# Weight units 96 to 147 loaded in pairs of 2 MB by a kernel for a hybrid attention and retention block

## The chip, the cores and the metric

The kernel runs on all 8 cores of one Trainium2 chip. The metric is the device time of one execution on the slowest core, in microseconds; "before" is the median of three runs, 503.66 us (502.16 to 505.54).

## What is computed

One layer of a chunk-causal encoder block on 256 tokens of width 2048, all in float32 (the reference, cut):

```
h = _rmsnorm(x, norm_w)
aq, ak, av, az, rq, rk, rv, rz, ga, gr = _split_cols(h @ w_in)
o_a = _window_attention(aq, ak, av, q_norm_w, k_norm_w, sinks)    # 32 heads, 4 key heads, window 128
o_r = _retention(rq, rk, rv, ret_gn_w)                            # 8 heads, chunks of 64
y_a = (o_a * silu(az)) @ w_br_attn
y_r = (o_r * silu(rz)) @ w_br_ret
merged = sigmoid(ga) * y_a + sigmoid(gr) * y_r
out = x + merged @ w_out
```

There are few tokens and many weights: each core computes one chunk of 64 tokens for one half of the output's columns, and for that it reads nearly all the weights once, from DRAM into SBUF.

## The kernel before

**The units.** The weights of one core stand in DRAM as 156 units of 1 MB in the order of use: each is 128 partitions x 2048 float32, so a row of a partition is 8 KB. `UNITS` names them. "Deep" units (0 to 3, then 16, 25, ... 79; 12 in all) hold the key, value and retention key projections, which need all 256 tokens: ScalarE and VectorE split them in two parts (`split_hi`, L357, and `split_lo`, L486), and TensorE takes three products for each (L774 to L776). "Wide" units (all others, 144) need only the core's own 64 tokens and are multiplied as they are, by `wide_products` (L817, L822) and, for the last eight (148 to 155, the `w_out` units), by `out_products` (L847). Units 96 to 147 are all wide: the last gate projections, the attention branch's output projection (operand `gaT`), the retention values (`uT`, L817) and the retention branch's output projection (`grT`).

**The ring.** `w_raw` has 8 slots (`RING`); unit u lies in slot u % 8. Only SyncE issues loads, in `load_unit` (L302 to L318), one after the other in the order of units on one queue. Before each it waits, in order, for two things: that the unit that lay in the slot, u-8, was consumed (`wide_done` counts wide units that TensorE has finished, `deep_lo` the split parts), and that unit u-3 has landed (`IN_FLIGHT` = 3; a semaphore `raw_loaded` per slot, which each landing raises by 16). So three units are queued after each issue. The last unit, 155, goes in four parts of 256 KB with semaphores of their own, `last_loaded`.

**TensorE's order** is written out by hand in one loop over the units. After certain units it does smaller things: transposes (L744), attention scores, and, after 16 of the units 85 to 113, one of the 16 groups of products for `uT` (L940 to L942). Each unit waits for its own `raw_loaded`. Two accumulators, `wide_acc`, take turns every 8 units; VectorE or ScalarE frees one while the other fills. At the end `merged` is transposed after unit 149 for use from unit 150 on. VectorE and ScalarE walk the same list of units and do their parts at the same points.

Lines that the prediction speaks of: L310 and L313 in `load_unit` (SyncE's wait and the load), L318 (the last unit's parts), L337 (the store), L817, L822 and L847 (wide products), L940 to L942 (products for `uT`).

## Time and profile before

| | us |
|---|---|
| median of 3 runs | 503.66 (502.16 to 505.54) |
| the profiled execution's own time | 503.78 |
| span of its slowest core, 2 (first to last instruction) | 502.0 |
| spans of all 8 cores | 496.5 to 502.0 |
| TensorE busy in the span | 396.6 (79%) |
| moved by DMA in the span | 166.54 MB, mean 332 GB/s |

The profile is of one execution, on its slowest core unless another is named. Busy times are sums of instruction times and say nothing about who waits for whom; that is in the chain of waits (followed back from the last instruction) and in the view of waits. The windows give the busy time of each engine in a stretch, the granted clock of TensorE as a share of 2.4 GHz (PEclk; its lower level, 1.2 GHz, is 0.5), the DMA share (mean busy share of the core's 16 DMA engines) and what they moved.

### The profile page before, as it was taken

To read this page: it belongs to the slowest core of one execution; us is meant where nothing else is said; L and a number is where in the kernel's file an instruction comes from. 1 tells how busy PE (TensorE), PEld (TensorE's weight loads), DVE (VectorE), ACT (ScalarE), POOL (GpSimd) and SP (SyncE) were. 2 spreads that over 40 slices of the span, in tenths; PEclk is the share of its full clock that TensorE was granted. 3 is DMA by queue.
4 is the path that set the end of the run, shared out by engine and by line. 5 is a ranking of instruction groups with operands and counts; after the bars stand their busy time and mean duration, and the time that the engine had idled before them with its cause. 6 is when DMAs were issued, how large, how long until landed. Compare 5 with 4: busy or idle time off the path is not lost.

```text
span 502.0 us, 4632 instructions; the slowest of 8 cores (496.5 to 502.0 us)
## 1 busy us (share of the span) xinstructions
PE 396.6 (79%) x1952; PEld 182.6 (36%) x1952; DVE 97.0 (19%) x176; ACT 71.9 (14%) x116; POOL 1.4 (0%) x6
## 2 busy tenths in 40 slices
PE   3589778899968977696959999998876676756676
PEld 2353242554515342342515534333323343212143
DVE  1654413442013110101004401011010021210100
ACT  1641210452021210101013211000010000000000
POOL 0000000000000000000000000000000000000000
PEclk9989989899997999898998999999999999999998
DMA  8999999999999999999999999999999999999995
GB/s 199 336 345 338 340 346 338 329 332 337 349 339 349 341 321 345 336 343 337 347 345 322 337 336 348 344 345 347 324 338 339 341 345 341 349 333 334 337 338 181
DMA packets 24068, 166.54 MB, mean 332 GB/s; under 512 B 2864, under 2 KB 3248, under 8 KB 4080
## 3 DMA queue, kind: packets, MB, share of 16 engines
q1 hardware_dynamic: 23984, 166.25, 98.1%
q8 instruction: 15, 0.25, 0.2%
q14 instruction: 5, 0.04, 0.0%
q0 software_dynamic: 64, 0.00, 0.0%
HBM read 165.98 MB, written 0.26 MB: 331 GB/s over the span
## 4 chain that ended last, share of the span: by engine, by line
DMA 84%; PE 13%; DVE 1%; SPq 1%; issue 1%; ACT 0%
DMA w_raw<-stream 81%; PE wide_acc L822 6%; DMA w_raw<-w_out 4%; PE wide_acc L847 1%; PE deep_acc L774 1%; PE deep_acc L776 1%; PE deep_acc L775 1%; PE deep_acc L940 1%; PE mis L926 1%; PE deep_acc L941 1%; PE deep_acc L942 1%; DVE w_lo L486 0%; ACT w_hi L357 0%; PE mis L744 0%; SPq L310 0%
## 5 line engine op out<-in xcount | busy, mean ns | idle before, releaser
L822 PE MATMUL wide_acc<-w_raw,hT_own 128*64 128x512 f32 x704 | 164.0, 605 | 16.8 <-DMA w_raw<-stream 16.8
L822 PEld LDWEIGHTS wide_acc<-w_raw,hT_own 128*64 128x64 f32 x704 | 46.3, 137 | 113.8 <-issue 80.6
L774 PE MATMUL deep_acc<-w_hi,hT_hi 128*128 128x512 f32 x80 | 38.7, 484 | 28.5 <-DVE w_lo L486 28.5
L486 DVE TENSOR_TENSOR w_lo<-w_raw,w_hi 128x1024 fp32r<-128x1024 f32 x24 | 28.5, 1222 | 125.4 <-ACT w_hi L357 125.3
L822 PE MATMUL wide_acc<-w_raw,grT 128*64 128x512 f32 x128 | 31.0, 604 | 18.0 <-DMA w_raw<-stream 17.9
L817 PE MATMUL wide_acc<-w_raw,uT 128*64 128x256 f32 x256 | 31.2, 385 | 17.5 <-DMA w_raw<-stream 17.5
L776 PE MATMUL deep_acc<-w_hi,hT_lo 128*128 128x512 f32 x80 | 36.9, 461 | 0.0
L775 PE MATMUL deep_acc<-w_lo,hT_hi 128*128 128x512 f32 x80 | 36.8, 460 | 0.0
L822 PE MATMUL wide_acc<-w_raw,gaT 128*64 128x512 f32 x128 | 31.0, 605 | 6.6 <-DMA w_raw<-stream 6.6
L357 ACT ACTIVATE w_hi<-w_raw 128x1024 fp32r<-128x1024 f32 x24 | 24.2, 1048 | 69.6 <-DMA w_raw<-stream 65.4
L774 PEld LDWEIGHTS deep_acc<-w_hi,hT_hi 128*128 128x128 f32 x80 | 18.4, 230 | 41.4 <-DVE w_lo L486 19.8
L817 PEld LDWEIGHTS wide_acc<-w_raw,uT 128*64 128x64 f32 x256 | 17.4, 136 | 31.5 <-DMA w_raw<-stream 21.4
L822 PEld LDWEIGHTS wide_acc<-w_raw,grT 128*64 128x64 f32 x128 | 8.0, 136 | 39.2 <-DMA w_raw<-stream 24.9
L847 PE MATMUL wide_acc<-w_raw,mT 128*64 128x256 f32 x128 | 16.8, 415 | 5.6 <-DMA w_raw<-w_out 5.6
L776 PEld LDWEIGHTS deep_acc<-w_hi,hT_lo 128*128 128x128 f32 x80 | 18.4, 230 | 4.7
L775 PEld LDWEIGHTS deep_acc<-w_lo,hT_hi 128*128 128x128 f32 x80 | 18.6, 233 | 4.0
L680 DVE TENSOR_SCALAR uT<-deep_acc,vec 128x512 f32<-128x512 f32 x8 | 6.0, 751 | 69.5 <-PE deep_acc L942 69.5
L822 PEld LDWEIGHTS wide_acc<-w_raw,gaT 128*64 128x64 f32 x128 | 7.8, 136 | 25.8 <-DMA w_raw<-stream 15.2
L847 PEld LDWEIGHTS wide_acc<-w_raw,mT 128*64 128x64 f32 x128 | 10.2, 147 | 12.0 <-issue 4.6
L940 PE MATMUL deep_acc<-aT_hi,x_hi 128*128 128x512 f32 x32 | 14.3, 447 | 0.0
L466 ACT ACTIVATE uT<-deep_acc,vec 128x512 f32<-128x512 f32 x8 | 5.5, 688 | 59.0 <-PE deep_acc L942 59.0
L744 PE MATMUL mis<-tab,x_s 128*128 128x128 f32 x32 | 6.6, 357 | 8.3 <-DMA tab<-tables 6.1
(126 smaller groups left out, 198.4 us busy)
## 6 DMA issues: line engine op xcount, KB each, us to landing
w_raw<-stream SPq DMA_DIRECT2D x148, 1024.0 KB, 9.2
w_raw<-w_out SPq DMA_DIRECT2D x7, 1024.0 KB, 9.5
x_s<-x SPq DMA_DIRECT2D x2, 512.0 KB, 6.0
x_s<-x SPq DMA_DIRECT2D x1, 1024.0 KB, 12.1
w_raw<-w_out SPq DMA_DIRECT2D x4, 256.0 KB, 7.4
out<-out_s SPq DMA_DIRECT2D x2, 128.0 KB, 4.1
tab<-tables SPq DMA_DIRECT2D x1, 146.0 KB, 4.9
decay_s<-decay SPq DMA_DIRECT2D x1, 128.0 KB, 9.9
```

The source lines that it names most:

```text
L357: nc.scalar.activation(w_hi[:, s % W_SLOTS].rearrange("p k n -> p (k n)"), w_raw[:, u % RING, e * WIDE_KT * NB:(e + 1) * WIDE_KT * NB], AC ...
L466: nc.scalar.activation(uT[:, c, :], deep_acc[0][:, :], ACT.Copy, scale=vec[:, V_NORM + c:V_NORM + c + 1]).then_inc(uT_ready[0], 1)
L486: nc.vector.tensor_tensor(w_lo[:, s % W_SLOTS].rearrange("p k n -> p (k n)"), w_raw[:, u % RING, e * WIDE_KT * NB:(e + 1) * WIDE_KT * NB], ...
L680: nc.vector.tensor_scalar(uT[:, c, :], deep_acc[1][:, :], vec[:, V_NORM + c:V_NORM + c + 1], None, ALU.mult).then_inc(uT_ready[1], 1)
L744: return nc.tensor.transpose(dst, src, ident)
L774: nc.tensor.matmul(dst, hT_hi[:, kt, toks], hi, start=(kt == 0), stop=False)
L775: nc.tensor.matmul(dst, hT_hi[:, kt, toks], lo, start=False, stop=False)
L776: ins = nc.tensor.matmul(dst, hT_lo[:, kt, toks], hi, start=False, stop=(kt == KT - 1))
L817: ins = nc.tensor.matmul(acc[a * CHUNK:(a + 1) * CHUNK, cols], uT[:, kt, h * CHUNK:(h + 1) * CHUNK], w[:, k, a, cols], start=(first and i ...
L822: ins = nc.tensor.matmul(acc[a * CHUNK:(a + 1) * CHUNK, :], own_cols(pair, kt), w[:, k, a, :], start=first, stop=last)
L847: ins = nc.tensor.matmul(acc[a * CHUNK:(a + 1) * CHUNK, 0:OUT_NB], own_cols(W_OUT, kt), w[:, k, a, :], start=False, stop=(kt == KT - 1))
L940: nc.tensor.matmul(dst, x_hi[:, t, cols], aT_hi[:, t, :], start=(t == 0), stop=False)
```

## The change

Units are loaded by a plan, `LOAD_PLAN`: up to unit 95 one by one, units 96 to 147 in pairs, 148 to 155 one by one again. A pair is one transfer of 2 MB: 128 rows of 16 KB, into two neighbouring slots. In DRAM the two units of a pair are interleaved by partition, so that each row's 16 KB lie together and the pair is one contiguous piece; this is done on the host (`by_load`), outside the timed program. A pair raises the semaphore of its first slot alone, by 16; `LANDED` holds for each unit which semaphore and which count say that it has landed.

Before a pair u, u+1 SyncE waits that both u-8 and u-7 were consumed, and that unit u+1-4 has landed. For a single unit nothing changes: u-8 consumed, u-3 landed.

```
+LOAD_PLAN = ((96, 1), (148, 2), (156, 1))
...
+LOADS = []
+for _until, _count in LOAD_PLAN:
+    LOADS += [(u, _count) for u in range(sum(c for _, c in LOADS), _until, _count)]
...
+for _first, _count in LOADS:
+    _loads_of_slot[_first % RING] += 1
+    for _i in range(_count):
+        LANDED[_first + _i] = (_first % RING, 16 * _loads_of_slot[_first % RING])
...
+        def wait_landed(engine, u):
+
+            slot, count = LANDED[u]
+            engine.wait_ge(raw_loaded[slot], count)
...
-            def load_unit(u):
-
-                if u >= RING:
-                    kind, n = UNITS[u - RING]
+            def load_units(u, count):
+
+                for v in range(max(u, RING), u + count):
+                    kind, n = UNITS[v - RING]
...
-                if u >= IN_FLIGHT:
-                    landed = u - IN_FLIGHT
-                    sp.wait_ge(raw_loaded[landed % RING], 16 * (landed // RING + 1))
-                src = stream[u] if u < len(UNITS) - OUT_UNITS else w_out[u - (len(UNITS) - OUT_UNITS)]
+                landed = u + count - 1 - max(IN_FLIGHT, 2 * count)
+                if landed >= 0:
+                    wait_landed(sp, landed)
+                flat, start = (stream, u) if u < len(UNITS) - OUT_UNITS else (w_out, u - (len(UNITS) - OUT_UNITS))
+                src = flat[start * P:(start + count) * P, :].rearrange("(p c) e -> p (c e)", c=count)
+                slots = slice(u % RING, u % RING + count)
                 if u < LAST:
-                    sp.dma_start(w_raw[:, u % RING, :], src).then_inc(raw_loaded[u % RING], 16)
+                    dst = w_raw[:, slots, :].rearrange("p c e -> p (c e)")
+                    sp.dma_start(dst, src).then_inc(raw_loaded[u % RING], 16)
...
+def by_load(units, first_unit):
...
+            load = units[first - first_unit:first - first_unit + count]
+            rows.append(load.transpose(1, 0, 2).reshape(count * P, UNIT_ELEMS))
+    return np.concatenate(rows)
```

ScalarE's `split_hi` and TensorE's `wide_products` and `out_products` call `wait_landed` in place of their own wait. No compute instruction is added, removed or moved; the loads on SyncE go from 155 whole ones to 129.

SyncE's queue where the single loads end: before, these are units 95 to 100, each 2048 elements a row.

```order
L313 DMA w_raw<-stream 128x2048 [waits raw_loaded4,wide_done]
L313 DMA w_raw<-stream 128x2048 [waits raw_loaded5,wide_done]
L313 DMA w_raw<-stream 128x2048 [waits raw_loaded6,wide_done]
L313 DMA w_raw<-stream 128x2048 [waits raw_loaded7,wide_done]
L313 DMA w_raw<-stream 128x2048 [waits raw_loaded0,wide_done]
L313 DMA w_raw<-stream 128x2048 [waits raw_loaded1,wide_done]
```

The same place now: unit 95, then the pairs 96/97, 98/99, 100/101 and 102/103.

```order
L333 DMA w_raw<-stream 128x2048 [waits raw_loaded4,wide_done]
L333 DMA w_raw<-stream 128x4096 [waits raw_loaded5,wide_done]
L333 DMA w_raw<-stream 128x4096 [waits raw_loaded7,wide_done]
L333 DMA w_raw<-stream 128x4096 [waits raw_loaded0,wide_done]
L333 DMA w_raw<-stream 128x4096 [waits raw_loaded2,wide_done]
```

The first pair waits for unit 93 (slot 5), the second for 95 (slot 7), and from there each waits for the landing of the last pair but one.

SyncE's queue where the pairs end: before, units 146 to 152.

```order
L313 DMA w_raw<-stream 128x2048 [waits raw_loaded7,wide_done]
L313 DMA w_raw<-stream 128x2048 [waits raw_loaded0,wide_done]
L313 DMA w_raw<-w_out 128x2048 [waits raw_loaded1,wide_done]
L313 DMA w_raw<-w_out 128x2048 [waits raw_loaded2,wide_done]
L313 DMA w_raw<-w_out 128x2048 [waits raw_loaded3,wide_done]
L313 DMA w_raw<-w_out 128x2048 [waits raw_loaded4,wide_done]
L313 DMA w_raw<-w_out 128x2048 [waits raw_loaded5,wide_done]
```

Now: the pairs 144/145 and 146/147, then units 148 to 152.

```order
L333 DMA w_raw<-stream 128x4096 [waits raw_loaded4,wide_done]
L333 DMA w_raw<-stream 128x4096 [waits raw_loaded6,wide_done]
L333 DMA w_raw<-w_out 128x2048 [waits raw_loaded0,wide_done]
L333 DMA w_raw<-w_out 128x2048 [waits raw_loaded2,wide_done] x2
L333 DMA w_raw<-w_out 128x2048 [waits raw_loaded4,wide_done]
L333 DMA w_raw<-w_out 128x2048 [waits raw_loaded5,wide_done]
```

Unit 148 waits for the pair 144/145 (slot 0), and 149 and 150 both wait for slot 2, which is the pair 146/147.

TensorE's queue at the first units of the retention values: before, units 116 to 118, each with the semaphore of its own slot.

```order
L817 MATMUL wide_acc<-w_raw,uT 64x256 [waits uT_odd_ready,raw_loaded4,uT_even_ready,wide_free1]
L817 MATMUL wide_acc<-w_raw,uT 64x256 x7
L817 MATMUL wide_acc<-w_raw,uT 64x256 [waits raw_loaded5]
L817 MATMUL wide_acc<-w_raw,uT 64x256 x7
L817 MATMUL wide_acc<-w_raw,uT 64x256 [waits raw_loaded6]
```

Now:

```order
L837 MATMUL wide_acc<-w_raw,uT 64x256 [waits uT_odd_ready,raw_loaded4,uT_even_ready,wide_free1]
L837 MATMUL wide_acc<-w_raw,uT 64x256 x7
L837 MATMUL wide_acc<-w_raw,uT 64x256 [waits raw_loaded4]
L837 MATMUL wide_acc<-w_raw,uT 64x256 x7
L837 MATMUL wide_acc<-w_raw,uT 64x256 [waits raw_loaded6]
```

The order of matmuls is the same; both units of a pair wait for one semaphore, which is raised when the whole pair has landed.

## Rows read from the trace of the kernel before

**Rows 1.** The page's head and its second part: 40 slices of the span

```profile
span 502.0 us, 4632 instructions; the slowest of 8 cores (496.5 to 502.0 us)
PE 396.6 (79%) x1952; PEld 182.6 (36%) x1952; DVE 97.0 (19%) x176; ACT 71.9 (14%) x116; POOL 1.4 (0%) x6
...
DMA  8999999999999999999999999999999999999995
GB/s 199 336 345 338 340 346 338 329 332 337 349 339 349 341 321 345 336 343 337 347 345 322 337 336 348 344 345 347 324 338 339 341 345 341 349 333 334 337 338 181
DMA packets 24068, 166.54 MB, mean 332 GB/s; under 512 B 2864, under 2 KB 3248, under 8 KB 4080
```

**Rows 2.** The chain that ended last, share of the span by engine, line

```profile
DMA 84%; PE 13%; DVE 1%; SPq 1%; issue 1%; ACT 0%
DMA w_raw<-stream 81%; PE wide_acc L822 6%; DMA w_raw<-w_out 4%; PE wide_acc L847 1%; PE deep_acc L774 1%; PE deep_acc L776 1%; PE deep_acc L775 1%; PE deep_acc L940 1%; PE mis L926 1%; PE deep_acc L941 1%; PE deep_acc L942 1%; DVE w_lo L486 0%; ACT w_hi L357 0%; PE mis L744 0%; SPq L310 0%
```

**Rows 3.** DMA view of 330 to 472 us: 40 slices, the queue, the loads

```profile
GB/s 342 344 355 344 337 365 325 335 309 339 323 346 328 358 335 325 348 337 346 330 360 344 339 325 355 355 323 332 328 385 344 325 355 330 328 330 328 337 337 342
DMA packets 6613, 48.19 MB, mean 339 GB/s; under 512 B 735, under 2 KB 735, under 8 KB 735
...
q1 hardware_dynamic: 6608, 48.11, 99.9%
...
w_raw<-stream SPq DMA_DIRECT2D x43, 1024.0 KB, 9.3
```

**Rows 4.** SyncE's waits in total (us, times, longest), and L313's issues

```profile
SPq L310 <- DMA w_raw<-stream: 387.1, 143, 3.8
...
SPq L313 <- PE wide_acc L822: 1.6, 6, 0.3
```

```profile
L313 SPq DMA_DIRECT2D w_raw<-stream x148: 327/328/442, 2.6 to 463.3; - x148
```

**Rows 5.** Windows by stage: busy us of each engine, PEclk, DMA share, GB/s

```profile
314.00:390.00 76.00, 63.12 (x294) 24.98 (x292) 5.89 (x8) 5.41 (x7) 0.00 (x0) 1.00 1.00 340
390.00:472.00 82.00, 53.72 (x322) 21.36 (x318) 9.74 (x32) 1.00 (x3) 0.00 (x0) 1.00 1.00 340
```

**Rows 6.** Timeline of TensorE, two units of the retention values

```profile
376.84 1.95 PE L817 MATMUL wide_acc<-w_raw,uT 128*64 128x256 f32 x16 [1.02 <-DMA w_raw<-stream]
379.96 1.95 PE L817 MATMUL wide_acc<-w_raw,uT 128*64 128x256 f32 x16 [1.18 <-DMA w_raw<-stream]
```

**Rows 7.** Timeline of core 0 from 340 us: TensorE and SyncE

```profile
340.82 0.55 PE L940 MATMUL deep_acc<-aT_hi,x_hi 128*128 128x512 f32 x1
...
341.20 19.17 SPq L313 DMA_DIRECT2D w_raw<-stream  x7
...
342.61 4.43 PE L822 MATMUL wide_acc<-w_raw,gaT 128*64 128x512 f32 x16
...
348.77 4.43 PE L822 MATMUL wide_acc<-w_raw,gaT 128*64 128x512 f32 x16
```

**Rows 8.** Window of core 0, columns as in rows 5

```profile
311.00:390.00 79.00, 79.00 (x310) 32.62 (x308) 7.27 (x10) 6.09 (x8) 0.00 (x0) 0.81 1.00 335
```

**Rows 9.** Core 5: timeline of TensorE, and windows around it

```profile
406.88 5.45 PE L817 MATMUL wide_acc<-w_raw,uT 128*64 128x256 f32 x32 [1.97 <-DMA w_raw<-stream]
```

```profile
407.00:411.00 4.00, 4.00 (x24) 2.03 (x26) 0.00 (x0) 0.00 (x0) 0.00 (x0) 0.60 1.00 358
411.00:415.00 4.00, 3.80 (x32) 2.10 (x28) 0.69 (x1) 0.00 (x0) 0.00 (x0) 0.97 0.97 305
```

**Rows 10.** The chain's last pieces in order of time, and windows at the end

```profile
463.33 9.89 DMA w_raw<-stream
...
482.38 9.88 DMA w_raw<-w_out
...
492.31 7.11 PE wide_acc L847 x48
```

```profile
493.00:494.00 1.00, 1.00 (x8) 0.60 (x6) 0.00 (x0) 0.00 (x0) 0.00 (x0) 0.50 0.83 293
...
495.00:496.00 1.00, 1.00 (x6) 0.49 (x5) 0.00 (x0) 0.00 (x0) 0.00 (x0) 0.50 0.59 216
496.00:497.00 1.00, 1.00 (x10) 0.68 (x8) 0.00 (x0) 0.00 (x0) 0.00 (x0) 0.81 0.10 39
```

**Rows 11.** Spans and mean granted clocks of the fastest and the slowest core

```profile
core 1: 496.5 us, clock 0.866
core 2: 502.0 us, clock 0.966
```

More of the change, by code:

```diff
@@ L79 @@
 IN_FLIGHT = 3
+LOAD_PLAN = ((96, 1), (148, 2), (156, 1))
 W_SLOTS = 2
 UNIT_ELEMS = DEEP_KT * NB
+LOADS = []
+for _until, _count in LOAD_PLAN:
+    LOADS += [(u, _count) for u in range(sum(c for _, c in LOADS), _until, _count)]
+assert sum(c for _, c in LOADS) == len(UNITS)
+LANDED = {}
+_loads_of_slot = [0] * RING
+for _first, _count in LOADS:
+    _loads_of_slot[_first % RING] += 1
+    for _i in range(_count):
+        LANDED[_first + _i] = (_first % RING, 16 * _loads_of_slot[_first % RING])
 T_IDENT, T_DIST, T_SLOPE, T_ZETA = 0, P, 2 * P, 2 * P + LH
@@ L325, in _ @@
             sp.dma_start(x_s[:, 1, halves[1]], x[P:SEQ, halves[1]]).then_inc(x_loaded[1], 16)
-            for u in range(DEEP_UNITS):
-                load_unit(u)
+            for first, count in LOADS[:DEEP_UNITS]:
+                load_units(first, count)
             sp.dma_start(x_s[:, 0, :], x[0:P, :]).then_inc(x_loaded[2], 16)
-            for u in range(DEEP_UNITS, len(UNITS)):
-                load_unit(u)
-                if u == Q_T_AT:
+            for first, count in LOADS[DEEP_UNITS:]:
+                load_units(first, count)
+                if first <= Q_T_AT < first + count:
                     sp.dma_start(decay_s[OWN, :], decay).then_inc(decay_loaded, 16)
@@ L351, in split_hi @@
                 u = UNITS.index(("deep", n))
-                act.wait_ge(raw_loaded[u % RING], 16 * (u // RING + 1))
+                wait_landed(act, u)
                 for e in range(2):
@@ L804, in wide_products @@
                     pe.wait_ge(grT_ready, c // 4 + 1)
-                pe.wait_ge(raw_loaded[u % RING], 16 * (u // RING + 1))
+                wait_landed(pe, u)
                 w = w_raw[:, u % RING, :].rearrange("p (k a n) -> p k a n", k=WIDE_KT, a=2)
@@ L839, in out_products @@
                 if u < LAST:
-                    pe.wait_ge(raw_loaded[u % RING], 16 * (u // RING + 1))
+                    wait_landed(pe, u)
                 w = w_raw[:, u % RING, :].rearrange("p (k a n) -> p k a n", k=OUT_KT, a=2)
@@ L1007, in weight_stream @@
     by_kind = {"wide": np.concatenate(wide), "deep": np.concatenate(deep)}
-    return np.stack([by_kind[kind][n] for kind, n in UNITS[:-OUT_UNITS]])
+    return by_load(np.stack([by_kind[kind][n] for kind, n in UNITS[:-OUT_UNITS]]), 0)
+def by_load(units, first_unit):
+    import numpy as np
+    rows = []
+    for first, count in LOADS:
+        if first_unit <= first < first_unit + len(units):
+            load = units[first - first_unit:first - first_unit + count]
+            rows.append(load.transpose(1, 0, 2).reshape(count * P, UNIT_ELEMS))
+    return np.concatenate(rows)
 def out_stream(w_out, half):
     w = w_out[:, half * HALF:(half + 1) * HALF].reshape(2, OUT_STEPS, 2, P, 2, OUT_PARTS, OUT_NB)
-    return w.transpose(5, 1, 3, 0, 2, 4, 6).reshape(OUT_UNITS, P, UNIT_ELEMS)
+    units = w.transpose(5, 1, 3, 0, 2, 4, 6).reshape(OUT_UNITS, P, UNIT_ELEMS)
+    return by_load(units, len(UNITS) - OUT_UNITS)
 def build_program(bacc):
@@ L1023, in build_program @@
     x = given("x", (SEQ, D))
-    stream = given("stream", (len(UNITS) - OUT_UNITS, P, UNIT_ELEMS))
-    w_out = given("w_out", (OUT_UNITS, P, UNIT_ELEMS))
+    stream = given("stream", ((len(UNITS) - OUT_UNITS) * P, UNIT_ELEMS))
+    w_out = given("w_out", (OUT_UNITS * P, UNIT_ELEMS))
     vectors, tables, decay = given("vectors", (P, V_COLS)), given("tables", (P, T_COLS)), given("decay", (CHUNK, RET_COLS))
```

## The prediction

> **What bounds the kernel now.** I read the page of the profile from the top. Its first two parts [rows 1] show TensorE busy 79% of the 502.0 us, every other compute engine far less, and in all forty slices but the first and the last the DMA engines at 90% or more, moving 321 to 349 GB/s. 166.54 MB pass in one execution, so the time is nearly bytes over rate. The chain of waits [rows 2] says the same: 84% of the span is a DMA on its way, 81% of it weights, and TensorE has 13%.
>
> Next, is the rate limited by how transfers are issued or by what the engines can pull? Narrowed to 330 to 472 us, the DMA view [rows 3] has the queue busy 99.9% at a mean of 339 GB/s, so 0.1% of 142 us, 0.14 us, is without a packet. One load takes 9.3 us from issue to landing, and three are queued, so one unit passes every 3.1 us; 1.049 MB at 340 GB/s is 3.08 us. The waits of the load queue [rows 4] show what SyncE waits for: 387.1 us in 143 waits for a landing, and only 1.6 us in six waits for TensorE to free a slot. The queue never runs dry, and the slots hardly ever hold it.
>
> Where the pairs lie: the last weight load that is no `w_out` unit, 147, is issued at 463.3 us [rows 4] and lands 9.89 us later in the chain [rows 10], at 473.2; 51 units of 3.1 us earlier, near 315, unit 96 lands. In the windows by stage [rows 5] the core there moves 340 GB/s at a DMA share of 1.00, and TensorE is busy 63 of 76 us and then 54 of 82 us. A unit there costs TensorE 1.95 us and then it waits 1 to 1.2 us for the next [rows 6].
>
> **The change part by part.**
>
> *Fewer, larger transfers.* 52 single loads become 26 pairs: 52 x 1.049 = 54.5 MB, at 340 GB/s 160.4 us. SyncE's own work halves, but that is hidden: it spends these microseconds waiting. What could be won at the seam between transfers is first the time in which an engine has no packet: 0.14 us in 142 [rows 3], half of it -0.1 us. The rest would have to come from the rate while busy, and no row of before has rows of 16 KB. I bound it from both sides by the forty bins of 3.55 us in rows 3: the ten fastest have a mean of 358 GB/s, the ten slowest 324. At 358 the 54.5 MB take 152.3 us (-8.1 us), at 324 168.3 us (+7.9 us). Bytes, source order and destination are the same, both cores of each pair keep reading, and the share is already 1.00, so I take the mean rate itself: 0.0 us.
>
> *How much is queued.* A single load waits for the landing of unit u-3, a pair for that of its own u-3 as well (u + 1 - 4). So at each issue two units are still queued, as before, 6.2 us of work; right after it there are four, not three. Nothing shrinks, so no engine runs dry: 0.0 us.
>
> *Free slots.* A pair needs the slots of u-8 and u-7, both, at the landing of u-3. TensorE may therefore be four units late (12.3 us) before SyncE waits for it, where a single load allows five. On core 2 it waits for its units [rows 6], so it is not behind. The tight case is cores 0 and 1: core 0 has a clock of 0.81 with TensorE busy 79.00 of 79.00 us [rows 8]. There SyncE issues the seven loads 108 to 114 from 341.20 us on, and TensorE starts on unit 102 at 342.61 and on 104 at 348.77 [rows 7]. The pair 108 needs unit 101, which ended just before the 0.55 us product at 340.82: a fraction of a microsecond to spare; and two units plus one product (342.61 to 348.77) take it 6.16 us, the pace of the loads (2 x 3.08). Any late slot would delay one issue by perhaps 1 us while 6.2 us are queued: 0.0 us, and it is paid only if lateness passes some 3 us. From unit 116 on TensorE gains 1 us a unit.
>
> *TensorE starts two units at once.* The first of a pair starts 3.1 us later than now, the second where it started before plus 1.95 us. Behind TensorE in the same order stand the products for uT, the transposes and the accumulators' readers on VectorE and ScalarE. All of them move with it by at most 3.1 us, and whatever reads them is pairs away; the last, the transpose of `merged` after unit 149, comes 6.2 us after 147 lands, and 147 then ends 3.9 us after landing in place of 2.0, with two VectorE operations to go. The load stream waits for none of it: 0.0 us.
>
> *The clock.* TensorE's idle gaps grow from 1.2 us every 3.1 to some 2.3 us every 6.2 (6.17 - 2 x 1.95). Core 5 shows what one such gap does [rows 9]: after 1.97 us idle it ran with a granted clock of 0.60 over 407 to 411 us (part of it at the 1.2 GHz level), two units took 5.45 us in place of 3.9, then it was back at 0.97, and DMA stayed at 1.00. So I expect such falls in many pairs and pay nothing: 5.45 is below 6.17. The Trainium skill, "TensorE: Matmul & The Clock Gate", section "HAM oscillation — how this bites in real kernels", says that matmuls in bursts with DMA waits between them start every burst at the lower clock; by that rule TensorE's busy time rises in all pairs, and core 5 agrees for its one gap.
>
> *Back to single loads.* Units 149 and 150 both wait for slot 2, that is for the whole pair 146/147. When it lands only unit 148 is queued, 3.1 us, where before it was two units. An engine that is ahead can run dry before 149's first rows reach it. At the end of the stream, where nothing follows, the share falls to 0.83, 0.59 and 0.10 within some three microseconds [rows 10]: engines stand 2 us or so apart. The cost lies between 0 and 3.1 us (the lost unit of queue); since most engines still have 1 to 3 us of work, I take +0.5 us, once.
>
> *The end.* From 482.38 us the chain is a load of 9.88 us, 7.11 us of TensorE and the store [rows 10]. All transfers there are as before: 0.0 us.
>
> Sum against the profiled execution's own time: 503.78 - 0.1 + 0.5 = 504.2 us. That execution lies 0.1 us above the median of 503.66, and the slowest and fastest core of one execution differ by 5.5 us [rows 11], so the sum is no change: I forecast 504.0 us.
>
> **The rivals.**
>
> *Faster per byte.* Half the packets and half the completions let each engine pull more while busy. For it: the bins of rows 3 reach 355 to 385 GB/s, so 340 is no hard ceiling over a few microseconds. Against it: they are always followed by slow ones, and the mean of every slice stays in 321 to 349 [rows 1]. At 358 GB/s over the whole part: 503.8 - 8.1 + 0.5 = 496.2 us. It shows as faster by over 1% (5 us, about what a measurement of this kernel tells from no change) only from 351 GB/s on. The Trainium skill speaks for it: "DMA: Bandwidth & Descriptors", section "Measured (HBM→SBUF, 128 partitions, SWDGE, issued from GpSimd)", has larger transfers nearer the peak, with its rates taken on a core alone. The trace, where the queue leaves 0.1% idle, shows no fixed cost that a larger transfer could still save.
>
> *Slower per byte.* Place: the same 160 us. Each engine holds one row for twice as long and up to four units are queued, so two cores that share a memory collide for longer. For it: the bins already swing between 309 and 385 GB/s under the same code [rows 3], so something outside the core decides. Against it: the order of bytes doesn't change. At 324 GB/s: 503.8 + 7.9 + 0.5 = 512.2 us; it decides from 330 GB/s downwards (+5 us).
>
> *TensorE becomes the bound by the clock.* If it stayed at 1.2 GHz through the 16 pairs 116 to 147, a pair would cost 7.8 us against 6.17: 16 x 1.63 = 26 us, of which the ring takes 12.3 - 3.9 = 8.4. That is 504.2 + 17.7 = 521.9 us. It decides from a mean clock of 0.63 (3.9 of 6.17). Core 5 recovered within 4 us [rows 9], so this is unlikely.
>
> *The change doesn't do what it says:* rows of 16 KB are cut into packets of 8 KB anyway. Then only the queueing differs and the time is the forecast's.
>
> **How the numbers follow.** Forecast (with the cut rows) 0.68, faster per byte 0.17, slower per byte 0.13, clock 0.02. Part of the two cases on the rate ends within 1%, but I leave the forecast's tails on the same sides, so faster by over 1% has 0.18, within 1% 0.67, slower 0.15. The range reaches from 498 us, two thirds of the way to the faster case, to 509 us, a little over halfway to the slower one: what lies beyond holds some 2 in 10. The likeliest case alone spans 501.5 to 506.5.
>
> **What would show it right or wrong.** Right: the span of the DMA view over the pairs has a share near 1.00 and 336 to 344 GB/s; the pairs take 12.3 us from issue to landing (four units); SyncE's waits for TensorE stay under some 5 us on every core; the granted clock falls below 1.00 in short pieces between 330 and 472 us, with no change to the DMA share; near the landing of 147 a dip of one or two microseconds in the share. Wrong: a rate in the pairs that differs by over 3% from that of the single loads in the same execution (rate rivals), or waits of SyncE for TensorE of 10 us and more with a share under 0.95 (the clock, or the slots on cores 0 and 1).

## The result, and the profile after

The changed kernel takes 512.00 us (median of 5 executions, 511.36 to 513.22) against 503.66 us before (also of 5): ratio 1.0168, 95% interval 1.0146 to 1.019. It is slower by 8.3 us, where I had forecast 504.0 us and a range of 498 to 509. Throughout, the ratios leave out executions in which one half of the chip lies well behind at a lower clock, which are rare except where rows of 16 KB meet a queue of two pairs (1 of 5 here, 10 of 12 in the last repetition), so the medians of all executions stand beside them.

The head and the second part of the page after (slices as in [rows 1]; this execution ran 511.36 us, its slowest core is core 7, not core 2):

```profile
span 509.6 us, 4580 instructions; the slowest of 8 cores (497.7 to 509.6 us)
PE 408.4 (80%) x1952; PEld 195.1 (38%) x1952; DVE 97.1 (19%) x176; ACT 71.9 (14%) x116; POOL 1.4 (0%) x6
...
DMA  8999999999999999999999999999999999999896
GB/s 203 338 345 341 342 342 325 336 330 338 343 352 340 337 336 338 343 345 347 347 341 320 334 345 346 334 343 329 329 327 332 307 332 325 319 305 301 301 296 237
DMA packets 20324, 166.54 MB, mean 327 GB/s; under 512 B 2448, under 2 KB 2832, under 8 KB 3664
```

The bytes are the same and there are 3,744 packets fewer than in [rows 1]: rows of 16 KB do pass as single packets. TensorE is busy 12 us longer, at a lower clock. The rate tells the story: from slice 28 on (about 344 us) it sinks from 340 to 300 GB/s, while the digits of the DMA share hardly move. A nine stands for 90% and more, so such a row can't show the loss; the windows can. Those of the pairs' stage and of what follows (columns as in [rows 5]):

```profile
314.00:390.00 76.00, 61.23 (x278) 26.34 (x276) 5.92 (x9) 5.41 (x7) 0.00 (x0) 0.98 1.00 333
390.00:472.00 82.00, 58.67 (x316) 26.75 (x312) 9.75 (x32) 1.00 (x3) 0.00 (x0) 0.83 0.98 316
472.00:510.00 38.00, 25.88 (x176) 12.72 (x172) 2.23 (x4) 0.60 (x1) 0.00 (x0) 0.96 0.83 274
479.00:492.00 13.00, 9.11 (x59) 4.32 (x61) 1.38 (x2) 0.60 (x1) 0.00 (x0) 0.96 0.87 260
```

Against [rows 5] the two parts of the stage fell from 340 to 333 and to 316 GB/s, and the share from 1.00 to 0.98 in the second. From 479 to 492 us, where single loads begin again, the core moves 260 GB/s at a share of 0.87. The window of the same 13 us in the kernel before:

```profile
479.00:492.00 13.00, 8.82 (x72) 5.29 (x70) 0.42 (x1) 0.60 (x1) 0.00 (x0) 1.00 1.00 341
```

The DMA view of 330 to 472 us after, as in [rows 3]:

```profile
DMA packets 3147, 45.79 MB, mean 322 GB/s; under 512 B 351, under 2 KB 351, under 8 KB 351
...
q1 hardware_dynamic: 3141, 45.71, 98.4%
...
w_raw<-stream SPq DMA_DIRECT2D x22, 2048.0 KB, 13.1
```

Queue busy 98.4% in place of 99.9%, 5% fewer bytes in the same time, and 13.1 us from issue to landing where two pairs at the old pace take 12.3. The loss is only partly idle time; the packets also take longer.

Now the chain, pieces of it from 348 us on (start, duration, what), then SyncE's waits. Line numbers have moved: L313 is now the wait in `wait_landed`, L333 the load, L837 and L842 the wide products.

```profile
348.67 13.05 DMA w_raw<-stream
...
361.80 13.48 DMA w_raw<-stream
...
387.92 14.27 DMA w_raw<-stream
...
402.23 5.30 PE wide_acc L837 x31
407.53 12.30 DMA w_raw<-stream
...
447.46 14.21 DMA w_raw<-stream
...
474.00 7.75 DMA w_raw<-w_out
```

```profile
SPq L313 <- DMA w_raw<-stream: 397.6, 115, 7.6
...
SPq L313 <- PE wide_acc L842: 6.1, 1, 6.1
...
SPq L333 <- PE wide_acc L842: 0.5, 2, 0.3
```

Each piece of two pairs should take 12.3 us; several take 13 to 14. The 5.30 us of TensorE and the one wait of 6.1 us look like the slot rival. They are not: the load issued at 407.53 us is pair 128/129, its slots held units 120 and 121, which TensorE had long finished, and pair 124/125, whose landing it also needs, lands at that same moment. A releaser is inferred, and here it is the wrong one. Without it SyncE waits 0.5 us for TensorE, and on all eight cores each pair from 100 on is issued within 0.1 us of the landing that it waits for (read from the landings), so slots hold nothing up.

Where the 7.6 us between the two spans come from, by the landings of the units (read from the packets; core 7 after against core 2 before):

```
unit 95 lands       311.6  against 311.5      0
unit 147 lands      479.3  against 473.2     +6.0   the pairs
unit 155 lands      505.8  against 497.3     +2.4   the last eight units
last landing to end   3.8  against 4.7       -0.9
```

The stage isn't slow everywhere. The window of 312 to 479 us on cores 4 and 7 after:

```profile
312.00:479.00 167.00, 127.51 (x666) 56.25 (x664) 17.02 (x42) 7.01 (x11) 0.00 (x0) 0.95 0.99 342
...
312.00:479.00 167.00, 126.01 (x614) 55.16 (x612) 16.39 (x41) 6.41 (x10) 0.00 (x0) 0.91 0.99 325
```

Core 4 moves 342 GB/s through the same pairs, core 7 is 5% below it (and core 6, its neighbour, at 324). The spans of the eight cores lie 12 us apart (497.7 to 509.6) where those before lay 5.5 apart [rows 11]. Whatever the loss is, it falls on some pairs of cores and not on others, and the metric takes the slowest.

Last, the exit of the pairs in fine windows on core 7, and SyncE's timeline around it:

```profile
479.50:480.00 0.50, 0.50 (x4) 0.20 (x5) 0.00 (x0) 0.00 (x0) 0.00 (x0) 1.00 0.75 311
480.00:480.50 0.50, 0.50 (x6) 0.14 (x2) 0.00 (x0) 0.00 (x0) 0.00 (x0) 1.00 0.12 49
480.50:481.00 0.50, 0.50 (x4) 0.14 (x2) 0.00 (x0) 0.00 (x0) 0.00 (x0) 1.00 0.15 66
481.00:481.50 0.50, 0.50 (x4) 0.14 (x2) 0.00 (x0) 0.00 (x0) 0.00 (x0) 1.00 1.03 147
481.50:482.00 0.50, 0.50 (x6) 0.15 (x3) 0.00 (x0) 0.00 (x0) 0.00 (x0) 1.00 0.55 98
482.00:482.50 0.50, 0.50 (x6) 0.14 (x2) 0.00 (x0) 0.00 (x0) 0.00 (x0) 1.00 0.65 229
482.50:483.00 0.50, 0.50 (x6) 0.05 (x2) 0.00 (x0) 0.00 (x0) 0.00 (x0) 1.00 0.99 393
```

```profile
479.38 0.80 SPq L333 DMA_DIRECT2D w_raw<-w_out  x2
```

At 479.38 us pair 146/147 has landed and SyncE issues 149 and 150. Only unit 148 is queued. The engines run out of it within a microsecond (share 0.12 and 0.15). The next packets start at 481.34 (read from the packets), 2.0 us after the issue; these first ones take 0.8 to 1.2 us each, where one of 8 KB mostly takes 0.31. The old rate is back only at 482.5, 3.1 us after the issue. That is core 7; on the eight cores of this profile the rate comes back 2.0 to 3.0 us after the issue, read in steps of half a microsecond. In these 3 us (479.5 to 482.5) 0.45 MB pass where 340 GB/s make 1.02: 0.57 MB, 1.7 us. The whole window of 13 us lacks 13 x (341 - 260) / 340 = 3.1 us, of which 2.4 are left where unit 155 lands. So the first dip is about half of it: behind it the core moves 197 GB/s from 485 to 486 us and 205 to 213 from 487 to 489.

### The profile page after: what moved, and what is told of

It is laid out like the page before. It is cut to its first block, busy times and chain, and to the rows that moved or that the text cites. A ratio compares the mean times of both kernels' runs of the same rounds, so it can differ in the third digit from the quotient of the medians.

```text
span 509.6 us, 4580 instructions; the slowest of 8 cores (497.7 to 509.6 us)
## 1 busy us (share of the span) xinstructions
PE 408.4 (80%) x1952; PEld 195.1 (38%) x1952; DVE 97.1 (19%) x176; ACT 71.9 (14%) x116; POOL 1.4 (0%) x6
## 4 chain that ended last, share of the span: by engine, by line
DMA 78%; PE 17%; DVE 2%; ACT 1%; issue 1%; SPq 0%; DVEq 0%
DMA w_raw<-stream 73%; PE wide_acc L842 8%; DMA w_raw<-w_out 6%; DVE w_lo L506 1%; PE deep_acc L794 1%; PE wide_acc L837 1%; PE deep_acc L796 1%; PE deep_acc L795 1%; ACT w_hi L377 1%; PE mis L764 1%; PE mis L946 1%; PE wide_acc L867 1%; PE deep_acc L960 1%; PE deep_acc L961 0%; PE deep_acc L962 0%
## 5 line engine op out<-in xcount | busy, mean ns | idle before, releaser
L842 PE MATMUL wide_acc<-w_raw,hT_own 128*64 128x512 f32 x704 | 161.6, 599 | 11.7 <-DMA w_raw<-stream 11.7
L842 PEld LDWEIGHTS wide_acc<-w_raw,hT_own 128*64 128x64 f32 x704 | 46.2, 136 | 106.5 <-issue 81.2
L794 PE MATMUL deep_acc<-w_hi,hT_hi 128*128 128x512 f32 x80 | 41.5, 519 | 32.8 <-DVE w_lo L506 32.8
L837 PE MATMUL wide_acc<-w_raw,uT 128*64 128x256 f32 x256 | 37.3, 456 | 16.7 <-DMA w_raw<-stream 16.7
L842 PE MATMUL wide_acc<-w_raw,grT 128*64 128x512 f32 x128 | 34.7, 692 | 13.1 <-DMA w_raw<-stream 13.0
L795 PE MATMUL deep_acc<-w_lo,hT_hi 128*128 128x512 f32 x80 | 39.4, 492 | 0.0
L796 PE MATMUL deep_acc<-w_hi,hT_lo 128*128 128x512 f32 x80 | 38.8, 484 | 0.0
L794 PEld LDWEIGHTS deep_acc<-w_hi,hT_hi 128*128 128x128 f32 x80 | 20.2, 252 | 46.0 <-DVE w_lo L506 21.4
L842 PE MATMUL wide_acc<-w_raw,gaT 128*64 128x512 f32 x128 | 29.2, 598 | 7.7 <-DMA w_raw<-stream 7.7
L837 PEld LDWEIGHTS wide_acc<-w_raw,uT 128*64 128x64 f32 x256 | 22.4, 165 | 31.9 <-DMA w_raw<-stream 17.0
L842 PEld LDWEIGHTS wide_acc<-w_raw,grT 128*64 128x64 f32 x128 | 10.3, 157 | 35.8 <-issue 26.5
L842 PEld LDWEIGHTS wide_acc<-w_raw,gaT 128*64 128x64 f32 x128 | 8.7, 136 | 24.6 <-issue 15.3
## 6 DMA issues: line engine op xcount, KB each, us to landing
x_s<-x SPq DMA_DIRECT2D x2, 512.0 KB, 6.2
```

Of the source, the lines that this page charges most:

```text
L794: nc.tensor.matmul(dst, hT_hi[:, kt, toks], hi, start=(kt == 0), stop=False)
L795: nc.tensor.matmul(dst, hT_hi[:, kt, toks], lo, start=False, stop=False)
L796: ins = nc.tensor.matmul(dst, hT_lo[:, kt, toks], hi, start=False, stop=(kt == KT - 1))
L837: ins = nc.tensor.matmul(acc[a * CHUNK:(a + 1) * CHUNK, cols], uT[:, kt, h * CHUNK:(h + 1) * CHUNK], w[:, k, a, cols], start=(first and i ...
L842: ins = nc.tensor.matmul(acc[a * CHUNK:(a + 1) * CHUNK, :], own_cols(pair, kt), w[:, k, a, :], start=first, stop=last)
```

## The experiments

The theory after the result had two parts. **Exit:** the one moment with only a unit behind it costs some 2 us. **Queue:** inside the stage, at each issue, the two units of one pair are queued behind the landing one, and with long rows an engine that is ahead runs through them before new packets arrive. The rivals: rows of 16 KB are slower per byte as such (whatever is queued); larger transfers are; or issuing two units at once is (the burst). The edits are shown against the changed kernel and cut to the lines that matter. Each ratio is against the kernel before on the same chip, whose median was 509.7 us on the first chip and 512.2 to 512.5 on the second.

**e1: pairs of 2 MB, but of rows of 8 KB.** Two rows of 8 KB in each partition in place of one of 16; DRAM keeps the layout of single units.

```
-                src = flat[start * P:(start + count) * P, :].rearrange("(p c) e -> p (c e)", c=count)
+                src = flat[start * P:(start + count) * P, :].rearrange("(c p) e -> p c e", c=count)
-                    dst = w_raw[:, slots, :].rearrange("p c e -> p (c e)")
+                    dst = w_raw[:, slots, :]
```

> The pairs stay, 2 MB each and issued at the same points, but as 128 x 2 rows of 8 KB (DRAM keeps the single units' layout). Theory A (the row of 16 KB, one packet twice as long, is what spreads the engines): the stage's loss goes, only the change back to single loads stays, +2 us, ratio 1.004. Theory B (the size of the transfer and the one landing for two units): nothing changes, ratio 1.017 as with the change, share of 0.96 to 0.99 in the pairs.

1.0076 (1.005 to 1.0101), 513.7 against 509.7 us. Part of the loss is there without any long row, so row length alone is not the cause. The DMA view of 330 to 472 us has 329 GB/s on its slowest core, at a queue busy 99.4%. e2, which loses nothing, has 330 there, so by this view the stage of e1 is hardly disturbed. (By the landings, in the mean of the cores, it is 1.8 us long, but e9, which has the same stage, is 0.6 us short: one profile is not enough to tell.) Its exit is disturbed: the seven units 148 to 154 take 23.6 us in the mean of the cores, where the kernel before takes 21.4.

**e2: two single loads of 1 MB, back to back where the pair was issued**, each with the semaphore of its own slot.

```
+                    for i in range(count):
+                        rows = slice((start + i) * P, (start + i + 1) * P)
+                        sp.dma_start(w_raw[:, u % RING + i, :], flat[rows, :]).then_inc(raw_loaded[u % RING + i], 16)
```

> At the point of each pair two single loads of 1 MB are issued back to back, layout and rows as before; so up to four units are queued and SyncE acts every second unit. Theory A (row size): no loss, 1.000. Theory B1 (four units queued, or the issue in twos, is what costs): 1.010 to 1.014, without the dip after unit 147 since 149 waits for 146 alone. Theory B2 (the one landing of 2 MB costs): 1.000.

1.0014 (0.9981 to 1.0047), 510.2 against 509.7 us: the burst costs nothing. Each unit has its own semaphore here, so 149 is issued at the landing of 146 and 150 at that of 147, not both when a pair has landed, and the exit keeps its queue.

**e3: three pairs queued in the stage, the exit as in the change.**

```
-                landed = u + count - 1 - max(IN_FLIGHT, 2 * count)
+                landed = u + count - 1 - (6 if count == 2 else IN_FLIGHT)
```

> The change, with a third pair queued (a pair waits for the landing of the last pair but two, up to six units queued). If engines that run ahead go dry while one straggles (share 0.96 to 0.99, theory C), they now have two units more and the stage's loss goes: 1.004 to 1.006 with the dip at the end left; the spread between first and last engine may grow. If the packets themselves are slower whatever is queued (theory D), 1.015 to 1.018. SyncE may wait for TensorE on cores with a clock of 0.81, up to some 5 us in all.

1.0074 (1.0039 to 1.0109), 514.4 against 509.7 us, a little more than expected. Its DMA view of 330 to 472 us:

```profile
DMA packets 3270, 47.58 MB, mean 335 GB/s; under 512 B 365, under 2 KB 365, under 8 KB 365
...
q1 hardware_dynamic: 3263, 47.48, 99.7%
```

The stage is back at 335 GB/s and 99.7% with rows of 16 KB, on the slowest core. What is left of the loss is behind it, in the exit: its window of 472 to 480 us has a share of 0.81 and 275 GB/s.

**e4 and e13: only the exit mended.** Unit 149 waits for the landing of pair 144/145 and no longer for that of 146/147; its slot, that of 141, is free by then. From there on two units are queued at every issue. e13 is the same kernel again, in five rounds on the second chip.

```
+                if u == 149:
+                    landed = 145
```

> The change, with unit 149 issued together with 148, at the landing of the pair 144/145 instead of 146/147. If the dip after unit 147 (90 GB/s over 2 us on core 7) costs what the landings say (147 is 6.5 us later than before, 155 is 8.6 us later), some 2 us go: 1.012 to 1.013. If the dip is made good by the other cores or the tail, nothing: 1.017.

> e4 again (pairs with rows of 16 KB, unit 149 issued with 148), more rounds. If rows of 16 KB cost in the pairs when only two pairs are queued, the slowest core's mean over all executions is 3 us or more above the kernel before, and the four pairs of cores lie further apart within an execution than before does. If the going back was all, both are as before, as in e9.

e4: 1.0012 (0.9965 to 1.006), from 5 of its 10 executions, and 515.4 against 509.7 us over all of them. By the ratio that is far below what I expected, by the medians near it. e13: 1.007 (1.0036 to 1.0104), from 7 of 11, and 516.5 against 512.2 us. So the exit is a part, and by e13 a part of the loss stays. That the exit itself is mended the windows of e13 show, 472 to 478, 478 to 484 and 484 to 492 us, and then those of c1, the change again:

```profile
472.00:478.00 6.00, 4.03 (x20) 1.27 (x18) 0.00 (x0) 0.60 (x1) 0.00 (x0) 1.00 1.00 333
478.00:484.00 6.00, 3.65 (x16) 1.06 (x16) 0.00 (x0) 0.00 (x0) 0.00 (x0) 1.00 0.98 324
484.00:492.00 8.00, 7.32 (x36) 2.68 (x36) 1.38 (x2) 0.00 (x0) 0.00 (x0) 0.79 0.99 338
```

```profile
472.00:478.00 6.00, 4.80 (x22) 1.44 (x20) 0.00 (x0) 0.00 (x0) 0.00 (x0) 0.93 1.03 341
478.00:484.00 6.00, 3.39 (x16) 0.91 (x14) 0.00 (x0) 0.00 (x0) 0.00 (x0) 0.92 0.72 265
484.00:492.00 8.00, 8.00 (x51) 3.59 (x48) 1.38 (x2) 0.00 (x0) 0.00 (x0) 0.84 0.93 258
```

A share of 0.72 becomes 0.98, and 258 to 265 GB/s become 324 to 338.

**c1 and c2: the change again**, on the second chip, c2 in five rounds.

> The changed kernel itself once more, beside the others on their chip, as their control. From its first measurement: 1.0146 to 1.019. In its profile the eight last units take 3.2 to 3.3 us each (before 3.0) and the cores lie further apart than with the kernel before (spans 12 us apart, before 5.5).

> The changed kernel again, as control of e13 on the same chip: 1.010 to 1.017, some 2 to 4 us above e13, which is what the late issue of unit 149 costs.

c1: 1.0096 (1.0054 to 1.0138), from 7 of 10 executions, less than the first 1.0168; 518.0 against 512.3 us. c2: 520.9 against 512.2 us by the medians; its ratio of 1.0005 (0.9951 to 1.0058) rests on 2 of 12 executions and says next to nothing. By the medians of all executions the loss repeats with 6 and 9 us, and it scatters widely (509.9 to 528.9 us in c2).

**e8: six units queued from unit 96 on, exit included**, rows of 16 KB kept.

```
-                landed = u + count - 1 - max(IN_FLIGHT, 2 * count)
+                landed = u + count - 1 - (6 if u >= 96 else IN_FLIGHT)
```

> Three pairs queued as before in e3, and from unit 148 on single loads that wait for the landing of u-6, so that the depth never falls when the pairs end. Theory (engines that run ahead go dry in the pairs, and again at the exit): both losses go, 1.000 to 1.003 and the last eight units at 3.0 us. Rival (the long packets make one pair of cores slower than the others whatever is queued): 1.006 to 1.010 with the last eight units at 3.0 us.

1.001 (0.9982 to 1.0037), 512.6 against 512.3 us. Its DMA view of 330 to 472 us:

```profile
DMA packets 3293, 47.92 MB, mean 337 GB/s; under 512 B 367, under 2 KB 367, under 8 KB 367
...
q1 hardware_dynamic: 3286, 47.83, 99.8%
...
w_raw<-stream SPq DMA_DIRECT2D x22, 2048.0 KB, 18.6
```

The strongest of the runs: same bytes, same rows, same transfers as the change, only more of them queued, and the loss is gone, stage and exit. A rival that lays it on long rows or large transfers as such is out.

**e9: rows of 8 KB and the exit mended**, e1 and e4 together.

> Both partial cures together: pairs of 2 MB with rows of 8 KB (e1) and unit 149 issued with 148 (e4); the depth in the pairs stays two pairs. If e1's remaining loss is the going back to single loads (2.2 us of its 3.9), 1.002 to 1.004, the last units at 3.0 us and the cores no further apart than with the kernel before. If the transfer of 2 MB costs in itself, 1.006 to 1.008.

0.9987 (0.9956 to 1.0017), 512.2 against 512.5 us. With two pairs queued, short rows are enough to clear the stage. So the row length has a part in the stage: rows of 16 KB need the deeper queue, rows of 8 KB don't. e1 lost 3.1 us more than e9 in the mean of the cores, which is the exit's price once more, and the largest that I have for it.

**e10: single loads with one unit queued behind the landing one** from 96 to 147 (each waits for unit u-2), no pairs.

```
-LOAD_PLAN = ((96, 1), (148, 2), (156, 1))
+LOAD_PLAN = ((156, 1),)
-                landed = u + count - 1 - max(IN_FLIGHT, 2 * count)
+                landed = u + count - 1 - (2 if 96 <= u < 148 else IN_FLIGHT)
```

> No pairs at all; single loads of units 96 to 147 wait for the landing of u-2 in place of u-3, so that one unit, not two, is queued behind at each issue. It measures what a short queue costs. If one unit behind (3.1 us) doesn't cover the time from issue to first data for the engines that run ahead, each of the 52 loads loses some of it: at 0.5 us each 26 us, ratio 1.05; the share of 96 to 147 falls to 0.85 to 0.92. If one unit is enough, 1.000, and the dip behind the pairs needs another cause.

1.041 (1.0343 to 1.0477), 534.5 against 512.5 us. Its DMA view of 330 to 470 us:

```profile
DMA packets 5503, 40.12 MB, mean 287 GB/s; under 512 B 609, under 2 KB 609, under 8 KB 609
...
q1 hardware_dynamic: 5498, 40.05, 94.1%
```

The price of a unit too few, measured by itself with no pair in it: 22.1 us over 52 loads, 0.42 us for each. And the picture is that of the change, only stronger: idle time (94.1%) explains less than half of 287 against 340 GB/s, as the rest shows as packets that take longer.

**e11: single loads everywhere, five units queued.**

```
-IN_FLIGHT = 3
-LOAD_PLAN = ((96, 1), (148, 2), (156, 1))
+IN_FLIGHT = 5
+LOAD_PLAN = ((156, 1),)
```

> No pairs; five single units queued everywhere in place of three (a load waits for the landing of u-5). If some idle time of the DMA engines is left in the kernel before, it is won: 0.995 or less. By its trace (99.9% busy) there is none: 0.998 to 1.002. More bytes queued alone, without long packets, should cost nothing.

0.9988 (0.996 to 1.0017), 511.95 against 512.5 us. The kernel before has enough queued; more wins nothing.

**e5: pairs only from 96 to 121.** `LOAD_PLAN = ((96, 1), (122, 2), (156, 1))`.

> Pairs for units 96 to 121 only (13 of 26), then single loads. A cost per pair halves, the cost of going back to single loads (some 2 us, now at unit 122) stays: 1.009 to 1.011 if the change is at 1.017. If the going back is the whole cost: as the change. If it is made good in the 26 single units behind it: 1.005 to 1.006.

1.0114 (1.0065 to 1.0162), 517.7 against 512.3 us, from four executions. The expectation hung on a change of 1.017, and c1 gives 1.0096 on this chip, so by the ratios nothing has halved. But the stage's part was 2.0 us in the mean of the cores (e4 and e13 in the table below), half of it is 1.0, and the mean of these four executions is known to 0.9 us only: the ratio can't decide this. Its profile says more. The slowest core, 4, moves 314 and 317 GB/s in the windows of [rows 5], but the second of them holds the end of the pairs (121 lands at 402.4 us) and the exit. In finer windows:

```profile
400.00:405.00 5.00, 2.54 (x18) 1.58 (x20) 0.00 (x0) 0.00 (x0) 0.00 (x0) 0.85 0.48 152
...
430.00:450.00 20.00, 13.89 (x78) 6.10 (x80) 4.18 (x15) 0.20 (x1) 0.00 (x0) 0.91 1.01 340
450.00:472.00 22.00, 14.46 (x64) 4.13 (x62) 1.38 (x2) 0.60 (x1) 0.00 (x0) 1.00 1.00 336
```

By the landings, in the mean of the cores and against the pace of units 6 to 95, the pairs 96 to 121 take 1.5 us more, units 122 to 128 (the exit) 1.1 us more and units 129 to 147 1.1 us less. So the slowness ends with the pairs and their exit.

**e7: transfers of 1 MB whose rows are 16 KB**, each of 64 partitions, two for a pair.

> Rows of 16 KB, but in transfers of 1 MB: each pair goes as two loads of 64 partitions x 16 KB, paced one by one as single loads are (three queued), both halves awaited before either unit is used. If the rows of 16 KB (packets twice as long) make cores uneven and slow, it is 1.008 to 1.014 and the cores lie 9 us or more apart. If it is the 2 MB per landing, it is 1.000 to 1.003. No dip at the end in either case, since the pace never changes.

1.1759 (1.172 to 1.1798), 601.9 against 512.3 us. Its DMA view of 330 to 550 us:

```profile
DMA packets 3590, 47.06 MB, mean 214 GB/s; under 512 B 717, under 2 KB 717, under 8 KB 717
...
q1 hardware_dynamic: 3583, 46.96, 100.7%
...
w_raw<-stream SPq DMA_DIRECT2D x45, 1024.0 KB, 14.7
```

The queue is never idle and moves 214 GB/s. Half the partitions in a transfer costs far more than anything that I wanted to weigh, so this run doesn't separate row length from transfer size.

**All together.** The slowest core is a maximum of eight and scatters, so here are two numbers over all executions: how far the mean of the eight cores' spans lies above that of the kernel before on the same chip (standard error 0.3 to 0.9 us), and how far the four pairs of neighbouring cores (0 and 1, 2 and 3, and so on) lie apart in one execution (standard deviation of their mean spans). The last two columns are from the one profiled execution each, means of the cores, by landings: what the units 96 to 147 take beyond the pace of units 6 to 95 of the same execution, and what the seven units 148 to 154 take beyond the 21.4 us of the kernel before. In e5 the exit lies at unit 122 and counts under 96-147.

```
                              over all executions        one profile
                            mean of cores  pairs apart  96-147   148-154
before                            0         1.6 to 2.0     0.0     0
the change (first run)                      3.1            2.5     1.2
the change (c1, c2)          +3.6, +4.1     3.0, 3.3    0.5, 2.1   1.7, 1.8
exit mended (e4, e13)        +2.0, +2.1     3.3, 3.2  -0.7, -1.0   0.4, 0.5
pairs 96 to 121 (e5)             +3.3       3.1            1.5     0.5
rows of 8 KB (e1)                +3.5       2.0            1.8     2.2
six queued in the pairs (e3)     +2.5       2.3           -1.2     1.8
rows 8 KB, exit mended (e9)      +0.4       1.7           -0.6     0.4
six queued, exit too (e8)        +0.4       1.8           -1.3     0.6
two singles at once (e2)         +0.3       1.9            0.6     0.4
five singles queued (e11)        +0.2       0.7           -1.6    -0.3
```

The exit repeats best: 1.2 to 2.2 us in each of the five profiles that keep it, 0.6 or less in all that don't, and 1.5 to 3.1 us in the mean of the cores (change less exit mended 1.5 to 2.1, e3 less e8 2.1, e1 less e9 3.1). The stage's part is less steady. Profiles that have pairs, two of them queued, show between -1.0 and 2.5 us for it, and with no cause at all two kernels that lose nothing lie at 0.6 and -1.6. In the profiles of e4 and e13 the stage loses nothing; their +2.0 us, and their pairs of cores 3.2 to 3.3 us apart, come from the executions as a whole. Over the executions that their ratios count, though, the excess is 0.6 us in e4 and 1.9 in e13, and the pairs of cores lie 2.1 and 2.4 us apart (e8 and e9: 1.8 and 1.7), so what stays when only the exit is mended is less sure than the exit itself and rests on e13. With the exit as in the change the same holds more firmly: over the executions counted the pairs of cores lie 3.0 us apart in the first run and in c1, 3.1 in e5 (c2 has only two that count, at 1.7). So, as far as these runs tell, the stage's loss is a matter of the execution and of the pair of cores: rows of 16 KB with two pairs queued set some pair of cores back (over 3 us apart over all executions, where everything else in the table has 2.3 or less, and e7 and e10 2.6), and the slowest core pays it.

A likely reason is in how far the 16 engines of a core stand apart at one load (from the first engine's last packet to the last engine's, mean over the loads from unit 96 to 147). Before: 2.4 us on core 2, 2.1 to 2.7 on all. The change's first profile, with what its pairs take beyond the core's own pace of units 6 to 95:

```
core                      0     1     2     3     4     5     6     7
engines apart, us        3.4   3.5   3.6   3.3   2.5   2.6   4.5   3.8
pairs beyond pace, us    3.5  -1.1   3.2   4.2  -2.1   0.0   5.9   6.4
```

Core 1 is the exception. Over the 48 cores of the six profiles with rows of 16 KB and two pairs queued (the change three times, e4, e13, e5), the 24 whose engines stand less than 3.0 us apart lie between -3.1 and 1.7 us, and the 12 with 3.53 us and more all lost, 1.3 to 6.4 us; between them both occur. By itself the distance costs nothing: with 12 us queued in place of 6 it is 2.9 to 6.5 us in e3 and e8 and, with rows of 8 KB, 5.4 to 9.3 us in e11, and the stage loses nothing. With a short queue it is small (1.4 to 1.5 us in e10). So it grows with what is queued, and at two pairs queued it is larger with rows of 16 KB than with rows of 8 KB (e1: 1.9 to 2.9).

## Why the prediction was wrong

Point by point, in its own order:

- **What bounds the kernel** was right: bytes over rate. TensorE's busy time and clock changed and cost nothing.
- **Fewer, larger transfers, 0.0 us.** Right as a term of its own: e8 has the same transfers and rows and takes the time of before. The rival *faster per byte* is gone with it, by the same run. The Trainium skill, "DMA: Bandwidth & Descriptors", section "Anatomy of one DMA — SWDGE (gpsimd) path", gives each DMA of that path a fixed cost of some 2 us. By it, doubling the size would spread this cost over twice the bytes; here, with loads issued from SyncE and more than one queued, e8 shows nothing of the kind (337 GB/s with transfers of 2 MB, against 339 with 1 MB in [rows 3]).
- **How much is queued, 0.0 us.** This is the step that failed. "Nothing shrinks, so no engine runs dry" compared the smallest queue at an issue (two units, 6.2 us) with that of before and found it the same. But the queue is counted from the last engine's landing, and must cover two things on the first engine: its lead over the last (the distance above), and the time from an issue to the restored rate, 2.0 to 3.1 us at the exit. Before, that makes 2.4 + 3.1 = 5.5 us at most, against 6.2 queued: just enough. In the pairs it is 4.5 + 2.0 = 6.5 on core 6 and 3.8 + 3.1 = 6.9 on core 7: the engine most ahead lacks 0.3 to 0.7 us of work at an average issue. Core 7's pairs landed 6.0 us later than before, 0.23 for each of the 26. On cores 4 and 5, which lost nothing, the sum is at most 2.6 + 3.1 = 5.7. The account by means is not complete: cores 0 and 2 come to 5.6 to 5.9 us by it and lost over 3 us all the same. That a deeper queue takes the loss away was shown (e8, e3 in the stage), and so that shorter rows do (e9); that both work through the lead is worked out from these numbers, not shown. I had no term for the lead, though [rows 10] show engines some 2 us apart at the end of the stream, and I used them one step later.
- **Free slots, TensorE starting two at once, the clock: 0.0 us each.** Right. SyncE waits 0.5 us for TensorE once the misread wait is taken off; the granted clock fell to 0.83 in 390 to 472 us on core 7, as forecast, and e9, with 0.92 to 0.94 over its span against 0.95 to 0.97 in e11, takes the same time.
- **Back to single loads, +0.5 us.** The place and the mechanism were right, the size was not: 2.4 us on the slowest core, 1.2 to 1.8 by the landings of 148 to 154 in the three profiles of the change, inside the bounds of 0 to 3.1. In the mean of the cores over all executions it is 1.5 to 3.1 us. I had taken the value near the lower bound because most engines would still have 1 to 3 us of work; on core 7 the issue takes 2.0 us to show the first packets and 3.1 to bring back the rate, so this work is used up. The Trainium skill, "DMA: Bandwidth & Descriptors", section "Latency and other measured facts", has a first byte after about 0.6 us and an access to memory that takes 2 us under high load. The 2.0 to 3.1 us here from issue to restored rate lie around their sum of 2.6 and far from the first alone. By that sum the term would have been, as an estimate from this page, 2.6 - (3.1 - 2.4) = 1.9 us for the engine most ahead, in place of 0.5.
- **The end, 0.0 us.** -0.9 us on the slowest core, nothing that a run here separates from chance.
- **The rivals.** *Slower per byte* gives 512.2 us against 512.0 measured, and that agreement is luck. Its mechanism was a rate that falls because of long rows, over all 160 us, at 324 GB/s. The window of the pairs did have 325 on core 7, but 342 on core 4, and e8 gives 337 with the same rows. On the slowest core it had the right place for 6.0 of the 7.6 us between the spans, but only part of the cause: rows of 16 KB did cost, and only with two pairs queued. *TensorE as the bound* didn't happen. *Rows cut to 8 KB* is refuted by the packets.
- **The range.** It treated the slowest core as if it moved with the mean. The mean of the cores rose by some 4 us (c1, c2); the rest is the spread between the pairs of cores (1.6 to 2.0 before, 3.0 to 3.3 with the change).

What stays open. Why rows of 16 KB spread the engines of a core more, and why a whole pair of cores falls behind together (6 and 7 at 324 and 325 GB/s) while another keeps 342, no run settled. Whether the stage's loss is proportional to the number of pairs is open too: e5's ratio, with half of them, is no smaller than c1's, but a half is 1 us, which four executions don't resolve. That a core once set back would stay slow after the pairs is not what e5's profile shows (340 and 336 GB/s from 430 us on). And e7, which was to tell row length from transfer size, can't, because of its 64 partitions; at two pairs queued only e9 against e13 does (transfers of 2 MB in both, 0.9987 with rows of 8 KB, 1.007 with rows of 16).

## What to carry to other kernels

Where loads are chained by landings, work out for each issue how many microseconds are queued behind it at that moment, and set it against the time from issue to restored rate plus the lead of the fastest DMA engine; here 2.0 to 3.1 us plus a lead of 2.4 to 4.5 us against 6.2. The same number of bytes queued need not be enough when rows and transfers grow, and the place where the size changes back deserves a count of its own. Where the share already stood at 1.00, larger transfers won nothing (e8), and if they are wanted for another reason, deepen the queue with them.

## What the runs showed that I had not expected

- At the exit on core 7 new packets started 2.0 us after an issue and the full rate was back 3.1 us after it; on the eight cores the rate took 2.0 to 3.0 us.
- A queue that is one unit short costs 0.42 us for each load of 1 MB (e10), and shows in two ways: idle time (94.1% busy) and packets that take longer.
- Loads of 64 partitions move 214 GB/s where 128 partitions make 340, with the queue full (e7).
- The engines of one core stand 2.4 us apart at a load of 8 KB rows and up to 4.5 us at a pair of 16 KB rows, and more with more queued: up to 6.5 us with six units (e8), up to 9.3 with five single ones (e11), at no cost.
- The kernel before took 503.7, 509.7 and 512.3 us in the three comparisons, more than most edits here moved it. Only ratios on one chip mean something.
